# Gate weights in four rounds through two residual rows, and weight tiles 3 and 4 loaded ahead of them

**Trace summary.** The page is one execution under the profiler, slowest core; times in us unless marked ns, Lnnn a source line. Parts: engine busy times, 40 slices in busy tenths (PEclk is TensorE's granted clock), DMA queues, the critical chain, the costliest instruction groups (busy, mean ns, idle before and its releaser), DMA issues.

```text
span 1198.3 us, 14520 instructions; the slowest of 8 cores (1187.8 to 1198.3 us)
## 1 busy us (share of the span) xinstructions
PE 1137.0 (95%) x5900; PEld 929.4 (78%) x5900; DVE 691.2 (58%) x918; ACT 534.2 (45%) x751; POOL 239.2 (20%) x122
## 2 busy tenths in 40 slices
PE   6967999999999999999999988999999999989898
PEld 1356888888888888888878887887778787767786
DVE  1655875285636764486574547534441425888887
ACT  2440544344432443244532344444344435878664
POOL 0203412241214221341122354000010120001210
PEclk9997999999999999999999999999999999999999
DMA  9986401431132303231233343612130228996893
GB/s 269 260 133 207 109 24 38 167 93 36 36 133 82 89 18 118 76 110 32 74 113 117 100 130 97 244 36 106 36 123 1 106 71 261 317 347 231 297 338 140
DMA packets 30770, 159.21 MB, mean 133 GB/s; under 512 B 4968, under 2 KB 5096, under 8 KB 19056
## 3 DMA queue, kind: packets, MB, share of 16 engines
q1 hardware_dynamic: 24656, 130.36, 34.6%
q10 hardware_dynamic: 6048, 27.92, 7.5%
HBM read 148.79 MB, written 4.23 MB: 128 GB/s over the span
## 4 chain that ended last, share of the span: by engine, by line
PE 76%; DVE 9%; DMA 9%; ACT 3%; issue 1%; POOL 1%; SPq 1%; ACTq 0%; DVEq 0%
PE ps L2239 11%; PE ps L2241 11%; PE ps L2240 11%; DMA raw<-in_w_stream_dram 4%; DMA ada<-in_w_ada_dram 4%; PE ps L2891 3%; PE ps L2896 3%; PE ps L2886 3%; PE ps L2519 3%; PE ps L2254 3%; PE ps L2256 3%; PE ps L2258 3%; PE ps L2496 3%; PE ps L2676 2%; PE ps L2678 2%; PE ps L2677 2%
## 5 line engine op out<-in xcount | busy, mean ns | idle before, releaser
L2239 PE MATMUL ps<-act_hi,w_hi 128*128 128x512 f32 x480 | 191.3, 399 | 18.0 <-POOL w_lo L584 17.3
L2241 PE MATMUL ps<-act_hi,w_lo 128*128 128x512 f32 x480 | 188.5, 393 | 0.0
L2240 PE MATMUL ps<-act_lo,w_hi 128*128 128x512 f32 x480 | 188.0, 392 | 0.0
L582 POOL CAST w_hi<-raw 128x1024 fp32r<-128x1024 f32 x39 | 42.8, 1097 | 435.5 <-PE ps L2241 154.0
L2239 PEld LDWEIGHTS ps<-act_hi,w_hi 128*128 128x128 f32 x480 | 90.7, 189 | 35.7 <-POOL w_lo L584 17.7
L2241 PEld LDWEIGHTS ps<-act_hi,w_lo 128*128 128x128 f32 x480 | 90.5, 189 | 20.2
L2240 PEld LDWEIGHTS ps<-act_lo,w_hi 128*128 128x128 f32 x480 | 90.7, 189 | 16.3
L584 POOL TENSOR_TENSOR w_lo<-raw,w_hi 128x1024 fp32r<-128x1024 f32 x39 | 99.3, 2546 | 3.1
L863 ACT ACTIVATE pt_hi<-ps 128x640 fp32r<-128x640 f32 (+1 forms) x64 | 43.5, 680 | 123.9 <-PE ps L2496 123.9
L1727 DVE TENSOR_TENSOR pt_lo<-ps,pt_hi 128x640 fp32r<-128x640 f32 (+1 forms) x64 | 50.5, 789 | 82.0 <-ACT pt_hi L863 81.9
L637 POOL TENSOR_TENSOR bias<-bias,mask 128x1024 f32<-128x1024 f32 x8 | 18.9, 2386 | 218.2 <-DMA mask<-in_mask_t_dram 139.8
(11 more groups left out here) (474 smaller groups left out, 2692.3 us busy)
## 6 DMA issues: line engine op xcount, KB each, us to landing
act<-in_own_halves_dram SPq DMA_DIRECT2D x54, 1024.0 KB, 9.9
raw<-in_w_stream_dram SPq DMA_DIRECT2D x56, 512.0 KB, 3.8
ada<-in_w_ada_dram SPq DMA_DIRECT2D x4, 2048.0 KB, 28.9
rope_sb<-in_rope_dram ACTq DMA_DIRECT2D x4, 1024.0 KB, 5.2
stage<-in_x_t_dram ACTq DMA_DIRECT2D x8, 512.0 KB, 4.1
wa<-in_kv_halves_dram SPq DMA_DIRECT2D x4, 1024.0 KB, 8.8
qw<-in_q_halves_dram SPq DMA_DIRECT2D x4, 1024.0 KB, 7.0
wb<-in_kv_halves_dram SPq DMA_DIRECT2D x4, 1024.0 KB, 7.5
```

The source lines that it names most:

```text
L2239: nc.tensor.matmul(out, wh, xh, start=start, stop=False, skip_group_check=onto)
L2240: nc.tensor.matmul(out, wh, xl, start=False, stop=False, skip_group_check=onto)
L2241: return nc.tensor.matmul(out, wl, xh, start=False, stop=stop, skip_group_check=onto)
```

**Starting point.**

| what | value |
|---|---|
| times of three runs | 1200.71, 1205.09 (median), 1240.96 us |
| the profiled execution | 1200.12 us; span of its slowest core 1198.3 us |
| spans of the eight cores | 1187.8 to 1198.3 us |
| busy share of the span | PE 95%, DVE 58%, ACT 45%, POOL 20% |
| mean granted clock of PE | 0.983 to 0.990 |
| line 2239 (first matmul of a product), 480 times | 191.3 us busy, 18.0 us idle ahead of it, of which 17.3 for POOL's `w_lo` (line 584) |
| PE's wait for that tile, by core | 13.9 to 17.3 us |

**Task.**

```python
shift, scale, gate = adaln(c, w_ada, b_ada)      # silu(c) @ w_ada + b_ada, in three parts
h = rmsnorm(x, norm_g) * (1 + scale[:, None]) + shift[:, None]
q, k, v, za, u, bg, cg, zc = jnp.split(h @ w_in, SPLIT_POINTS, axis=-1)
...
attn = neighbourhood_attention(q, k, heads(v), kc, vc, rpb) * jax.nn.silu(za)
conv = gated_short_conv(u, bg, cg, zc, conv_w, conv_b)
x_new = x + gate[:, None] * (jnp.concatenate([attn, conv], axis=-1) @ w_out)
```

**Change tried.** The two rooms `gate_w` and `gate_w2` are no longer used. All eight gate tiles go in turn to residual rows 1 and 2, two at a time, in four rounds. The first round stays where the last two loads were, behind `gate_c`. The other rounds are issued by SyncE within the loop of weight tiles: round 2 ahead of tile 8, rounds 3 and 4 ahead of tile 9, each behind a wait until the sums of the round before are done (`ada_step`). With the six loads gone, weight tiles 2 and 3 stand right behind the write to `cond_dram`. The sums leave the key stage and come in pairs at the end of passes 0, 3, 6 and 9 of pair 0's attention loop; each pair waits for its own two tiles. In the key stage the shuffle of the keys (`half_turned(0, tC)`) now stands ahead of `head_rstd(1, tB)` in pair 0 too, as it did in the other pairs. The number of loads and sums is the same.

```diff
-        gate_w = alloc(st, "gate_w", [P, 4, D])
+        alloc(st, "gate_room", [P, 4, D])
...
-        GATE_W = [gate_w2[:, 0], gate_w2[:, 1], gate_w[:, 3], gate_w[:, 2], gate_w[:, 1], gate_w[:, 0],
-                  res[:, 1, :], res[:, 2, :]]
+        GATE_W = [res[:, 1 + m % 2, :] for m in range(8)]
+        GATES_BEFORE = {8: (2, 3), 9: (4, 5, 6, 7)}
...
-            sp.wait_ge(S["ada_used"], 3)
-            for m in range(2, 6):
-                gate_load(m)
-            sp.wait_ge(S["ada_used"], 4)
-            for m in range(2):
-                gate_load(m)
             tile_load(2)
             tile_load(3)
...
             sp.dma_start(gate_c, bcast(cond_dram, D)).then_inc(S["ada_in0"], 16)
-            gate_load(6)
-            gate_load(7)
+            gate_load(0)
+            gate_load(1)
...
             for h in range(3, N_TILES // 2):
                 for s in range(2):
+                    for m in GATES_BEFORE.get(2 * h + s, ()):
+
+                        sp.wait_ge(S["ada_step"], 8 + m - m % 2)
+                        gate_load(m)
                     sp.wait_ge(S["w_split"], 2 * h + s - 1)
...
-                dve.wait_ge(S["ada_in0"], 16 * 10)
+                dve.wait_ge(S["ada_in0"], 16 * (4 + 2 * (m // 2)))
...
-                for m in gates.get("keys", []):
-                    gate_sum(m)
                 head_rstd(0, tD)
-                for m in gates.get("spread", []):
-                    gate_sum(m)
                 normed(0, tC, vec[:, V_KG:V_KG + 1])
-                if not gates:
-                    half_turned(0, tC)
+                half_turned(0, tC)
                 head_rstd(1, tB)
-                if gates:
-                    half_turned(0, tC)
...
-            mix_pair(0, False, {"keys": [0, 1, 2], "spread": [3, 4, 5], 2: [6], 7: [7]})
+            mix_pair(0, False, {0: [0, 1], 3: [2, 3], 6: [4, 5], 9: [6, 7]})
```

More of the change, by code:

```diff
@@ L296, in program @@
         ctxF = alloc(st, "ctxF", [P, KT, C])
-        gate_w2 = alloc(st, "gate_w2", [P, 2, D])
+        alloc(st, "gate_room2", [P, 2, D])
         st.close()
```

**Estimate beforehand.** PE, busy for 95% of the span, was taken as the bound, so only its waits and low clock could be won. Terms summed to -12.4 us from 1200.12, giving 1187.7; 1.3 added made 1189, with 8 in 10 within 1181 to 1202.

**Outcome.** Run time went down by 0.82%.

The changed kernel took 1191.88 us by the median of 21 runs (lowest 1186.51); the kernel before, run beside it, 1200.83 by the median of 21 (lowest 1198.69). The ratio of the two kernels' times is 0.9918, with a 95% interval of 0.9895 to 0.9940: about 10 us less, within the two per cent that count as no change. The profiled execution took 1187.56 us against 1200.12, which is 12.6 us less.

The account below looks back on a forecast made before the run.

Parts of the forecast that it names:

- wait for the third tile: Before PE's work on weight tile 2: issued earlier, it lands at 79.3 and PE's wait falls from 17.25 to 2.6 us, -14.6.
- the clock behind it: After PE's wait for the third weight tile: a 2.6 us wait no longer drops PE to 1.2 GHz, -2.0 us, or 0.
- key stage: Removing six gate sums gains nothing; the earlier key shuffle slows a copy beside POOL's rope product, +0.4 us, at most 1.5.
- pass 6: Attention loop: two gate sums push back the next pt_lo copy, which PE reads, costing +1.6 us.
- pass 9: Attention loop: two gate sums stand until POOL's second split instruction is done and delay pt_lo, +2.2 us; otherwise 0.2.
- passes 0 and 3: Attention loop: two gate sums at the end of each fit before PE needs pt_lo or into DVE's free time, costing nothing.
- the rounds of loads: Gate loads in SyncE's queue: each round lands 5 us after the sums before it, so the waits cost nothing.
- Rival 1: No wait is left: the third weight tile lands before 77 on all slow cores, giving 1182.7 us; chance 0.18.
- Rival 2: The stall moves: clock not kept, key copy costs 1.5, landing 2 us later; 1193 to 1197 us; 0.16 with mild Rival 4.
- Rival 3: Slower than before: late gate loads hold DVE, PE and the next loads in a chain; about 1221 us; chance 0.04.
- Rival 4: Early issue changes nothing: the tile waits for the small write, losing the whole gain if until 92; mild form within Rival 2's 0.16.

Follow-up runs that it names:

- the late round: The changed kernel with another 4 KB write, in 4-byte pieces, in SyncE's queue ahead of round 2's gate loads; 1200.66 us in one execution.
- filling: The changed kernel with five matmuls on constants on PE ahead of its wait for weight tile 2; 1189.16 us by the median of 10, ratio 0.9938.

**Why the prediction was right, and where it was not.**

The forecast was 1189, and 1187.7 for the profiled execution. That execution took 1187.56, and the median of all runs is 1191.88; the range of 1181 to 1202 holds both. The mechanism of most steps held, but one step, the clock, failed, and that the total came out so close is in part luck. Step by step, with the profiled executions on either side:

| step | forecast, us | measured, us | from |
|---|---|---|---|
| wait for the third tile | -14.6 (2.6 left) | -15.1 (2.17 left, core 7) | PE's timeline |
| the clock behind it | -2.0 | -0.3 (7.48 to 7.18) | the 24 matmuls, cores 0 and 7 |
| key stage | +0.4 | +0.9 (1.0 + 0.6 for 0.7) | PE's waits |
| pass 6 | +1.6 | +1.3 | PE's waits |
| pass 9 | +2.2 | +1.8 | PE's waits |
| passes 0 and 3, the rounds of loads | 0 | 0 | no wait of PE, no DMA wait of DVE |
| sum | -12.4 | -11.4 | |

The span of the slowest core went from 1198.3 to 1185.8, so -12.5; the 1.1 us that the steps leave lie outside them. But that compares core 0 before with core 7 after. On core 7 alone the wait fell by 12.9 and the clock's part by 0.7, the steps add up to -9.6, and the span fell by 10.1; the other 2.4 us are that core 7 was not the slowest before. The sentence "Every other core has the same wait, so none stays behind as the slowest" did not hold: the waits for the tile were 13.9 to 17.3 us before and 0 to 3.8 after, and a core with one of the longer ones ended last.

**The tile: right, and by its reason.** On core 7 it landed 2.5 us behind the small write, at 78.1 (forecast 79.3), and POOL's split was slowed by DVE: 3.20 us for the second instruction where it takes 2.41 alone, that is 0.8 against 0.5 assumed. Moving the write behind the tiles removed the wait on all cores, which shows what the tile waited for. The Trainium skill, page "DMA: Bandwidth & Descriptors", section "Rules for kernel authors", says that a DMA whose last dimension is strided becomes one descriptor per element; the run with a second such write agrees, with 1184 packets under 512 B from 130 to 200 us on core 7 where 144 stood in the same stretch. The -14.6 is not the early tile's alone, though: with the sums left in the key stage the stall moved there, so the term rests on their leaving too, which the forecast put at nothing.

**The clock: wrong.** "A wait of 2.6 us is nearer to the first: -2.0 us" is the step that failed. It took two rows, 2.67 us kept and 2.81 us lost, as if a line ran between them. In the runs waits from 2.2 to 2.7 us went either way, and the longer ones all lost it. In the table the gain is 0.3 us and not 2.0, near the stated other end of 0: the cores that waited paid 1.7 to 2.5 us on top of their wait. That the time comes out close all the same is luck: the clock's 1.7 us and the key stage's 0.5 us too little are made up by 1.1 us outside the steps, 0.7 us in passes 6 and 9 and 0.5 us in the tile.

**Key stage: right in mechanism, too small.** The copy took 2.92 us (forecast 2.9), and restoring the old order gave 1.4 us back, close to the upper bound of 1.5. I had taken the value nearer to nothing. That the net loss is 0.9 and not 1.4 means that something else in this stage gained 0.5 us; the six sums that left would explain it, but no run took them away alone with the tile early.

**Passes 6 and 9: right.** 1.3 and 1.8 us for 1.6 and 2.2, and both went with the sums. The sum that began inside POOL's split stood until it was done, the dearer of the two prices that I had weighed. The Trainium skill, page "SBUF — State Buffer", section "SBUF: two separate sides", calls the port pair that VectorE and GpSimd share an exclusive lock, held for the whole instruction; 3.11 against 1.27 us agrees.

**The rounds of loads: right.** Six issues in 4.68 us are 0.8 us each and not the 0.6 that the forecast reads, which its 5 us for a round still covers. No DVE wait on them, and the late round puts the slack of round 2 at 8.3 us where the forecast's numbers make it 8.15.

**The rivals.** Rival 1 (no wait left) holds core by core: three cores had none, two under 0.6 us. But the time is that of the slowest core. In four of the six profiled executions with the tile behind the small write and no filling, three or four of the eight cores waited 1.8 us or more; in the other two (the old key order and the late round) none waited over 0.5 us, as rival 1 has it. Rival 2 (the stall moves) had the right parts in the clock and the key stage, not in the landing. Rival 3 did not happen and was shown to be possible. Rival 4 has its mechanism, as the tile did wait for the small write, but not its price: the write ended at 75.6, not at 92.

**Why the median gains less than the profile.** The 12 full-clock runs of the result go from 1186.51 to 1193.97 us with a median of 1189.1, and the profiled execution, at 1187.56, is the second lowest of them; 1191.88 is the median of all 21. The wait for the tile differs from core to core and from execution to execution, from 0 to about 4 us, and 1.7 to 2.5 us of clock can go with it. That this makes the spread is argued, not shown: the full-clock runs of kernels without it lie within 1.1 us of one another in each group, but these are two or three runs each.

**What to carry to other kernels.**

Here a large load behind a write of 4-byte pieces in one queue waited for that write; look at what stands ahead of a late load in its queue before making room behind it. When a load moves ahead, what it overtakes moves back, and work that waits for that must leave the path first: here the early tile alone won 0.3%, with an interval that reaches to no change. Work put into "free" time of VectorE was free here only where VectorE stood idle for long enough (passes 0 and 3, 10 and 14), and it took more than twice as long where GpSimd worked beside it (3.11 against 1.27 us). A wait of PE that is cut to 2 or 3 us may still cost its clock, so price it both ways or remove it whole.

**What was not expected.**

- The clock fell after 2.17 us without work on one core and held after 2.17 and 2.66 us on others, in the same place of the program. A row that shows it kept was no proof that the next one keeps it.
- The write of 4 KB took 15.5 to 25.1 us from issue to landing on cores 0, 1, 2 and 4 to 7 of the profiled execution, and 18.5 us alone at another place. It had looked like a detail of the queue.
- A plain copy of 128 x 1024 float32 took 0.69, 1.41 or 2.92 us, by what POOL did beside it.
